# A new order of steps on every engine in a fused encoder block on eight cores

## What was changed

The lists of steps of all five engines are put in a new order. No function that a step calls is changed: the operations, their operands and the waits inside each step are the same. Parts of the diff, one for each place that the text speaks of ("..." stands for what is left out):

```diff
# SyncE, the first transfers
     tokens(0)
+    load_token_gain()
+    tokens(1)
+    tokens(2)
     load_identity()
-    tokens(1)
+    unit("x", 0, 0)
+    load_step_weights()
+    tokens(3)
+    load_taps()
     first_half()
-    tokens(2)
-    load_token_gain()
-    tokens(3)
-    unit("x", 0, 0)
...
# TensorE, the first steps
     turn_tokens(1)
-    project_early(0, 0)
+    project_early(1, 0)
     turn_tokens(2)
     turn_tokens(3)
-    project_early(1, 0)
+    project_early(0, 0)
...
# TensorE, the first group
+    running_sums()
+    project(0, 5)
+    turn_sums()
...
+    project(1, 2)
     states(0, 0)
-    project(1, 1)
     states(0, 1)
     correlate(0)
+    conv_turn(1, 0)
+    project(1, 3)
...
# TensorE, attention and memory keys
+    scores(0, 2)
     branch(3, 0)
+    scores(0, 4)
     branch(3, 1)
     turn_memory(0, 0)
     turn_memory(0, 1)
+    scores(0, 6)
     turn_memory(1, 0)
     turn_memory(1, 1)
-    scores(0, 2)
+    scores(1, 0)
     memory_keys(0, 0)
...
# ScalarE, the first steps
-    load_roots()
     token_squares(0)
     token_root(0)
     token_squares(1)
+    token_squares(2)
     token_root(1)
-    first_high(0)
-    token_squares(2)
+    first_high(1)
     high_tokens(0, 0)
...
     high_tokens(1, 3)
+    load_roots()
     high_tokens(1, 4)
...
# ScalarE, before the feed-forward part
+    high_turned("ffn", 0)
     resid_squares(2)
-    high_turned("ffn", 0)
...
# VectorE, the first group
-    running_sums()
     store_rows()
...
     log_decay(0)
+    running_sums()
+    convolve(1, 0)
...
# VectorE, before the feed-forward part
     add_cross(0)
+    scale_resid(2, 0)
     add_cross(1)
-    scale_resid(2, 0)
     scale_resid(2, 1)
```

More of the change, by code:

```diff
@@ L503, in sync_program @@
     load_sums(0)
-    unit("z", 1, 0)
     unit("x", 2, 0)
     unit("z", 1, 1)
-    load_sums(1)
+    unit("z", 1, 0)
     unit("wb", 0, 0)
     unit("wb", 0, 1)
-    load_branch_gain()
+    load_sums(1)
+    unit("x", 2, 1)
     unit("bc", 2)
-    unit("x", 2, 1)
+    unit("z", 2, 1)
     unit("z", 2, 0)
-    unit("x", 3, 0)
-    unit("z", 2, 1)
     unit("wb", 1, 0)
     load_sums(2)
+    unit("x", 3, 0)
+    unit("x", 3, 1)
     unit("wb", 1, 1)
-    unit("x", 3, 1)
     unit("bc", 3)
+    unit("z", 3, 1)
     unit("z", 3, 0)
-    unit("z", 3, 1)
+    unit("wb", 2, 0)
+    load_sums(3)
     unit("k")
-    unit("wb", 2, 0)
     unit("wb", 2, 1)
-    load_sums(3)
+    unit("gate", 0, 0)
     unit("v")
-    unit("gate", 0, 0)
     unit("gate", 0, 1)
+    unit("gate", 1, 0)
     unit("gate", 1, 1)
-    unit("gate", 1, 0)
     unit("gate", 2, 0)
+    load_memory_gain()
     unit("gate", 2, 1)
@@ L542, in sync_program @@
     unit("mk", 1)
+    unit("wa", 1)
+    unit("wa", 3)
+    unit("mk", 3)
+    unit("wa", 2)
     unit("wa", 0)
-    unit("wa", 1)
-    unit("mk", 3)
+    unit("wo", 0)
     load_gain("g_cross", 0)
-    unit("wa", 3)
-    unit("wa", 2)
     unit("mv", 0)
+    unit("wo", 2)
     unit("wo", 1)
-    unit("wo", 0)
-    load_resid()
-    unit("wo", 2)
     unit("wo", 3)
-    unit("wq", 0)
     unit("mv", 1)
     unit("wq", 1)
+    unit("wq", 0)
+    load_resid()
+    unit("mv", 2)
+    unit("mv", 3)
     unit("wq", 2)
     unit("wq", 3)
-    unit("mv", 3)
     unit("wc", 0)
-    unit("mv", 2)
+    unit("wc", 1)
+    unit("wc", 3)
     unit("wc", 2)
-    unit("wc", 1)
+    load_gain("g_ffn", 2)
+    unit("gu", 3, 1)
     unit("gu", 0, 0)
-    load_gain("g_ffn", 2)
     unit("gu", 0, 1)
-    unit("wc", 3)
-    unit("gu", 3, 1)
     unit("down", 1)
-    unit("gu", 1, 1)
+    unit("gu", 2, 0)
     unit("gu", 1, 0)
     unit("gu", 2, 1)
-    unit("gu", 2, 0)
+    unit("down", 0)
+    unit("gu", 1, 1)
+    unit("gu", 5, 0)
+    unit("gu", 4, 0)
     unit("down", 2)
-    unit("down", 0)
+    unit("gu", 3, 0)
+    unit("gu", 6, 1)
     unit("gu", 4, 1)
-    unit("gu", 3, 0)
+    unit("down", 4)
+    unit("down", 3)
+    unit("gu", 7, 1)
     unit("gu", 5, 1)
-    unit("gu", 4, 0)
-    unit("gu", 6, 1)
-    unit("gu", 5, 0)
     unit("gu", 6, 0)
-    unit("down", 3)
     unit("down", 6)
-    unit("gu", 7, 1)
-    unit("down", 4)
+    unit("down", 5)
     unit("gu", 7, 0)
-    unit("down", 5)
-    unit("down", 7)
     unit("gu", 8, 0)
@@ L593, in sync_program @@
     unit("gu", 9, 0)
+    load_gain("g_final", 4)
+    unit("gu", 10, 0)
+    unit("down", 7)
     unit("gu", 9, 1)
-    unit("gu", 10, 0)
     unit("gu", 10, 1)
     unit("down", 8)
+    unit("down", 10)
     unit("down", 9)
-    unit("down", 10)
-    load_gain("g_final", 4)
     store_result(0)
@@ L1012, in tensor_program @@
     conv_turn(0, 1)
-    turn_query(1)
-    project(0, 5)
-    running_sums()
[L1016 to L1020, removed]
+    running_sums()
+    project(0, 5)
+    turn_sums()
+    own_columns("z", 0, 0)
+    conv_turn(0, 2)
+    own_columns("z", 0, 1)
+    project(1, 0)
+    conv_turn(0, 3)
+    turn_query(1)
+    project(1, 1)
     conv_turn(0, 4)
-    project(1, 0)
+    project(1, 2)
     states(0, 0)
-    project(1, 1)
     states(0, 1)
     correlate(0)
+    conv_turn(1, 0)
+    project(1, 3)
+    states(0, 2)
+    project(1, 4)
+    conv_turn(1, 1)
     offsets(0, 0)
-    states(0, 2)
-    project(1, 2)
+    project(1, 5)
     offsets(0, 1)
[L1031 to L1034, removed]
     own_columns("z", 1, 0)
-    conv_turn(1, 1)
-    own_columns("z", 1, 1)
     conv_turn(1, 2)
@@ L1045, in tensor_program @@
     states(1, 0)
+    states(1, 1)
     branch(0, 0)
-    states(1, 1)
     branch(0, 1)
+    correlate(1)
     states(1, 2)
-    correlate(1)
     offsets(1, 0)
@@ L1055, in tensor_program @@
     project(2, 3)
+    diagonal(1)
     project(2, 4)
@@ L1058, in tensor_program @@
     project(2, 5)
+    conv_turn(2, 2)
+    turn_y(1)
     own_columns("z", 2, 0)
-    conv_turn(2, 2)
-    diagonal(1)
     conv_turn(2, 3)
     own_columns("z", 2, 1)
-    turn_y(1)
     conv_turn(2, 4)
     project(3, 0)
+    states(2, 0)
     project(3, 1)
-    states(2, 0)
+    correlate(2)
+    offsets(2, 0)
     branch(1, 0)
+    states(2, 1)
     branch(1, 1)
-    states(2, 1)
+    conv_turn(3, 0)
     states(2, 2)
     project(3, 2)
-    correlate(2)
-    offsets(2, 0)
+    project(3, 3)
     offsets(2, 1)
-    conv_turn(3, 0)
-    project(3, 3)
+    conv_turn(3, 1)
+    diagonal(2)
     project(3, 4)
-    conv_turn(3, 1)
+    conv_turn(3, 2)
     project(3, 5)
     own_columns("z", 3, 0)
-    conv_turn(3, 2)
-    diagonal(2)
     conv_turn(3, 3)
     own_columns("z", 3, 1)
+    conv_turn(3, 4)
     turn_y(2)
-    conv_turn(3, 4)
     keys(0)
     keys(1)
+    branch(2, 0)
+    branch(2, 1)
     states(3, 0)
-    branch(2, 0)
+    states(3, 1)
     correlate(3)
-    states(3, 1)
-    branch(2, 1)
+    offsets(3, 0)
     values(0)
     values(1)
+    states(3, 2)
     own_columns("gate", 0, 0)
-    states(3, 2)
+    diagonal(3)
+    offsets(3, 1)
     own_columns("gate", 0, 1)
-    offsets(3, 0)
-    offsets(3, 1)
     own_columns("gate", 1, 0)
-    diagonal(3)
     own_columns("gate", 1, 1)
     own_columns("gate", 2, 0)
+    scores(0, 0)
+    turn_y(3)
     own_columns("gate", 2, 1)
-    turn_y(3)
     own_columns("gate", 3, 0)
     own_columns("gate", 3, 1)
-    scores(0, 0)
+    scores(0, 2)
     branch(3, 0)
+    scores(0, 4)
     branch(3, 1)
@@ L1547, in scalar_program @@
     read_tile(0, 0)
-    read_tile(0, 1)
     unit("q", 0, 0)
-    unit("q", 0, 1)
-    silu(0, 0)
     copy_step_rows()
     rates()
-    read_turned(0, 0)
+    silu(0, 0)
+    read_tile(0, 1)
+    magnitudes()
+    unit("q", 0, 1)
     read_tile(0, 2)
-    magnitudes()
     unit("q", 1, 0)
@@ L1559, in scalar_program @@
     unit("q", 1, 1)
+    read_query(0)
     unit("bc", 0)
-    read_query(0)
+    read_turned_query(0)
+    unit("z", 0, 0)
+    read_turned(0, 0)
+    unit("z", 0, 1)
     silu(0, 1)
     read_query(1)
-    unit("z", 0, 0)
+    read_turned(0, 1)
     silu(0, 2)
     read_tile(0, 4)
-    unit("z", 0, 1)
-    read_turned(0, 1)
-    read_turned_query(0)
+    unit("x", 1, 0)
+    silu(0, 3)
+    unit("x", 1, 1)
     read_tile(0, 5)
[L1571 to L1578, removed]
     unit("bc", 1)
     read_z(0)
+    read_turned(0, 2)
+    silu(0, 4)
+    read_tile(1, 0)
+    read_turned(0, 3)
+    read_turned_query(1)
+    sum_decays()
+    decay(0)
     keep_own(0)
+    read_tile(1, 1)
     read_turned(0, 4)
-    read_tile(1, 0)
+    silu(0, 5)
+    silu(1, 0)
     read_states(0, 0)
[L1585 to L1588, removed]
     read_tile(1, 2)
     unit("z", 1, 0)
-    silu(1, 0)
-    read_tile(1, 3)
-    unit("z", 1, 1)
     silu(1, 1)
     read_turned(1, 0)
+    read_tile(1, 3)
+    read_states(0, 1)
+    read_turned(1, 1)
     read_tile(1, 4)
+    unit("z", 1, 1)
+    silu(1, 2)
+    silu(1, 3)
+    read_tile(1, 5)
+    silu(1, 4)
     unit("x", 2, 0)
[L1598 to L1601, removed]
     read_turned(1, 2)
-    silu(1, 4)
+    read_turned(1, 3)
+    keep_own(1)
     unit("wb", 0, 0)
     read_z(1)
-    read_turned(1, 3)
     unit("wb", 0, 1)
```

(294 more changed lines are left out.)

126 lines of the change are left out of this document (59 added, 67 removed).

## The computation

```python
def mixer_block(x, ...):
    u = rms_norm(x, norm_mix)
    q, k, v, z, xbc, dt_raw, gate_raw = jnp.split(u @ w_in, cuts, axis=-1)
    y_attn = windowed_gqa(q, k, v, attn_sink) @ w_br_attn
    y_ssm = ssd_branch(xbc, z, dt_raw, ...) @ w_br_ssm      # depthwise conv, silu, two scans, gated norm
    gates = sigmoid(gate_raw)
    return (gates[..., :D_MODEL] * y_attn + gates[..., D_MODEL:] * y_ssm) @ w_out

def trunk(x, mem, params):
    x = x + mixer_block(x, ...)
    x = x + cross_attention(x, mem, ...)                    # 4 heads into 256 memory tokens
    x = x + swiglu_ffn(x, ...)                              # hidden width 2816
    return rms_norm(x, norm_final)
```

## Where the time went without the edit

| | before |
|---|---|
| median of 3 runs | 544.92 us (544.0 to 545.14) |
| profiled execution's own time | 543.4 us |
| its span on the slowest core (core 3) | 541.6 us |
| spans of the eight cores | 533.1 to 541.6 us |
| PE busy | 504.7 us (93%) |
| DVE busy | 427.2 us (79%) |
| ACT busy | 349.0 us (64%) |
| POOL busy | 78.6 us (15%) |
| DMA read and written | 117.5 MB, mean 217 GB/s |

### One profiled run, no edit

One profiled execution on the slowest core, in us unless ns is written; L12 is line 12 of the kernel. 1 busy time (PEld: TensorE's weight loads), 2 busy tenths in 40 slices (PEclk: granted clock), 3 DMA queues, 4 the chain that ended last, 5 costly groups with the idle time before them and its releaser, 6 DMA issues.

```text
span 541.6 us, 6864 instructions; the slowest of 8 cores (533.1 to 541.6 us)
## 1 busy us (share of the span) xinstructions
PE 504.7 (93%) x2673; PEld 421.6 (78%) x2673; DVE 427.2 (79%) x459; ACT 349.0 (64%) x415; POOL 78.6 (15%) x78
## 2 busy tenths in 40 slices
PE   2799999889999899999999899999999989999995
PEld 2788786677778677888887799978889868888784
DVE  2687886899979978988897777367875588988995
ACT  3785684457846448557677657745757588777773
POOL 0111022621453433255000000000000000000000
PEclk9899999989999899999999799999999999999998
DMA  8952925539242855186789951178989899699961
GB/s 201 308 184 107 301 110 116 197 137 326 81 157 78 168 196 180 77 170 219 275 278 334 322 194 74 35 270 258 320 272 286 266 338 347 250 292 335 341 235 39
DMA packets 18672, 117.47 MB, mean 217 GB/s; under 512 B 2192, under 2 KB 2640, under 8 KB 5968
## 3 DMA queue, kind: packets, MB, share of 16 engines
q1 hardware_dynamic: 18640, 117.03, 67.3%
HBM read 116.47 MB, written 0.56 MB: 216 GB/s over the span
## 4 chain that ended last, share of the span: by engine, by line
PE 66%; DVE 13%; DMA 8%; issue 6%; ACT 4%; POOL 1%; SPq 0%; DVEq 0%; POOLq 0%; ACTq 0%
PE ps L371 19%; PE ps L375 18%; PE ps L374 18%; DVE work L2076 5%; DMA late<-w_all_dram 3%; DVE ring L353 2%; DMA late<-mem_dram 2%; PE ps L859 2%; ACT w_hi L347 2%; DMA work<-sums_dram 2%; PE ps L685 1%; DMA ring<-w_all_dram 1%; PE ps L844 1%; ACT work L1235 1%; PE ps L699 1%
## 5 line engine op out<-in xcount | busy, mean ns | idle before, releaser
L353 DVE TENSOR_TENSOR ring<-ring,w_hi 128x2048 fp32r<-128x2048 f32 x69 | 159.0, 2311 | 21.8 <-ACT w_hi L347 21.4
L347 ACT ACTIVATE w_hi<-ring 128x2048 fp32r<-128x2048 f32 x69 | 132.4, 1920 | 46.5 <-PE ps L375 30.9
L371 PE MATMUL ps<-tokens,w_hi 128*128 128x512 f32 (+2 forms) x288 | 105.0, 364 | 7.4 <-DVE ring L353 3.8
L374 PE MATMUL ps<-tokens,w_hi 128*128 128x512 f32 (+2 forms) x288 | 100.9, 350 | 0.0
L375 PE MATMUL ps<-tokens,ring 128*128 128x512 f32 (+2 forms) x272 | 96.6, 355 | 0.0
L1235 ACT ACTIVATE work<-ps 128x512 f32<-128x512 f32 (+3 forms) x88 | 47.3, 553 | 64.0 <-PE ps L375 27.7
L2076 DVE SCALAR_TENSOR_TENSOR work<-work,taps,work 128x512 f32<-128x512 f32 (+1 forms) x96 | 79.3, 829 | 3.7 <-POOL work L1863 1.0
L371 PEld LDWEIGHTS ps<-tokens,w_hi 128*128 128x128 f32 x288 | 56.8, 197 | 17.0 <-issue 8.2
L371 PE MATMUL ps<-w_hi,work 128*128 128x512 f32 x164 | 65.7, 400 | 1.8 <-DVE work L1974 1.8
L375 PE MATMUL ps<-w_hi,work 128*128 128x512 f32 x164 | 64.5, 393 | 0.0
L374 PEld LDWEIGHTS ps<-tokens,w_hi 128*128 128x128 f32 x288 | 56.7, 197 | 7.5 <-issue 1.2
(11 more groups left out here) (210 smaller groups left out, 855.0 us busy)
## 6 DMA issues: line engine op xcount, KB each, us to landing
ring<-w_all_dram SPq DMA_DIRECT2D x69, 1024.0 KB, 8.6
late<-w_all_dram SPq DMA_DIRECT2D x14, 1024.0 KB, 11.5
tokens<-w_all_dram SPq DMA_DIRECT2D x11, 1024.0 KB, 13.8
work<-sums_dram SPq DMA_DIRECT2D x8, 512.0 KB, 8.0
work<-w_all_dram SPq DMA_DIRECT2D x4, 1024.0 KB, 14.7
work<-x_all_dram SPq DMA_DIRECT2D x4, 512.0 KB, 9.2
ring<-w_all_dram SPq DMA_DIRECT2D x2, 512.0 KB, 10.6
late<-g_ssm_dram SPq DMA_DIRECT2D x1, 1024.0 KB, 8.7
```

The lines of the kernel that those rows point to most:

```text
L347: act.activation(m.w_hi[:, u % NR_HI], m.raw[SLOT[u]], ACT.Copy).then_inc(sem["w_hi_ready"], 1)
L353: dve.tensor_tensor(m.w_lo[SLOT[u]], m.raw[SLOT[u]], m.w_hi[:, u % NR_HI].bitcast(F32), ALU.subtract).then_inc(sem["w_lo_dve"], 1)
L371: mm = pe.matmul(out, l_hi, r_hi, start=start, stop=False)
L374: pe.matmul(out, l_hi, r_lo, start=False, stop=False)
```

## Expected

TensorE was taken to bound the kernel, busy 504.7 of 541.6 us, so only its 37 us of idling and clock losses could move. Terms +2 + 0 - 4 - 1.3 = -3.3 us gave 541.6 us, between 536 and 548.5.

## Timing with the edit

The edit saved 1.6% of the run time.

The kernel after takes 536.0 us (median of 5 runs, 532.9 to 539.0) against 544.5 us for the kernel before (median of 5 runs; the table above has the first three). The ratio is 0.984, with a 95% interval of 0.9812 to 0.9869: 1.6% or 8.5 us faster. In some executions the cores of a die run at a lower granted clock whatever the kernel, and take some per cent longer; the ratios here leave these out. The profiled execution took 532.85 us, its slowest core (core 7) 531.1 us; before it was 541.6 us on core 3.

A forecast was written before the change was run, and what follows sets the result against it.

The forecast's parts named there:

- The start: Start of the kernel, up to the first projection: later table load and slower low half against an earlier third tile, about 2 us lost.
- The table load: At the start: the square root's table load, 1.28 us, now probably falls behind the landing of the tokens.
- GpSimd's slower low half: At the start: the first projection also waits for GpSimd's low half, 2.5 us against 1.2 us on VectorE.
- The first group: First group: decay exponents come earlier, but the 3.9 us wait for group 1's first silu probably reappears at the states: 0.
- The clock: Behind the wait at the memory's turning: granted clock of 0.79 and 0.53 for 5 us each, 3.4 us of TensorE's time.
- The memory: Turning of the memory: score products fill the 1.9 us wait; with 3.4 us of clock 5.3 us, 4 taken as gain.
- Before the feed-forward part: Before the feed-forward part: first half scaled ahead of the second addition, removing most of a 1.4 us wait, 1.3 us gained.
- the other side: Group 0's states stall TensorE about 4 us more than the replaced wait, memory's clock gain fails: about 548 us.

## Looking back

### Why the gain was larger than predicted

The prediction was 541.6 us, 3 us of gain; 8.5 us were measured, and 536.0 us lies at the very edge of the stated range. The direction was right. What was not priced was the stage in which the four groups of channels are projected, about 60 to 260 us.

The main cause of the measured gain is that TensorE no longer waits in that stage for steps that VectorE and ScalarE reached late, and keeps its full clock there. Before, the slowest core waited 3.9 us at 106 us, 1.3 us at 130 us (up to 2.8 us on others) and 0.5 and 2.05 us at 183 us, and its granted clock was half for 3.4 us at 112 and again at 187 us. With the new order up to the memory alone the kernel ran at 0.9888 of the old time (about 6 us less). In it TensorE of the median core idles 1.3 us between 60 and 260 us instead of 7.9 us, and loses nothing there to a half clock instead of 3.4 us. That is 10.0 us; the start takes back about 0.7 us of it, and a wait of 1.0 us at 267 us, which only that kernel has, takes another part.

The medians of eight cores make the account. Up to the turning of the merged branches every order has done the same work:

| | merged branches turned, us | span, us |
|---|---|---|
| before | 370.0 | 538.2 |
| new order up to the memory | 361.6 | 529.5 |
| whole new order | 355.4 | 525.1 |

So 8.4 us come from the start and the four groups, 6.2 us from the memory and the attention, and 1.5 us are given back behind them (370.0 - 355.4 = 14.6 against 538.2 - 525.1 = 13.1). Of the 6.2 us, 1.0 us is the wait at 267 us that only the middle kernel has, so the two parts are nearer to 9.4 and 5.2 us. The time follows the slowest core, which gained less than the median (541.6 - 531.1 = 10.5 us in the profiled executions).

Point by point:

- **The start, which the prediction made 2 us slower: too much.** The first projection began at a median of 16.2 us instead of 15.0 us. The table load did fall behind the landing of the tokens (1.28 us at 6.12 us), but two squares were through sooner. TensorE's first wait now ends with the identity's transfer (11.0 us), which the prediction had not seen. GpSimd's slower low half ended the wait just before the first projection, as predicted, on four cores (0.9 to 1.6 us). At the step sizes, which stand one half projection (8 x 0.353 = 2.8 us, three products to each step) earlier in the new list, the cores are at 28.0 us instead of 30.3 us, so only about 0.5 us of the loss is left. The Trainium skill (ScalarE: Activation LUTs, What ACT_TABLE_LOAD costs) gives about 1283 ns for a table load; the trace agrees, with 1.28 us.
- **The first group, "the 3.9 us wait probably reappears at the states: 0": the step that failed.** The wait did not reappear. The prediction saw that the running sums' trip through memory would start earlier but not by how much. It started 8.5 us earlier, VectorE began the exponents at 85.5 instead of 96.0 us and idled 2.3 instead of 6.2 us for the trip, and what the states need was ready 2.2 us before TensorE came to them. With this trip alone made earlier, in an otherwise old kernel, the wait at 106 us was gone on all cores.
- **The waits at 128 and 183 us, which were not in the sum at all: failed too.** They stood in the list of waits only as 4.3 us for VectorE's low parts, in four places, and I priced only the single longest rows. In each TensorE waited for the low part of a weight unit, listed behind VectorE's steps of the group (at 183 us after 0.5 us for VectorE's gated rows). With the sums' early trip alone they were left standing; the new order of the whole stage removes the first and most of the second. Which of its swaps does it was not tested one by one.
- **The clock, which was priced at the memory and nowhere else.** Two stretches of half clock in the group stage went on the slowest core; one came, behind the new wait at 174 us. Of the Trainium skill, TensorE: Matmul & The Clock Gate, Part 1: The HAM clock gate, names the two levels, 1.2 and 2.4 GHz; the profiled executions of both kernels agree, with a granted clock of 0.5 or 1.0.
- **The memory, where 5.3 us were seen and 4 us counted: right in kind, a little small.** The scores fill the 1.9 us wait and the clock stays at 1.00. Around the memory and attention the new order gained 3.4 and 5.9 us alone (two cores) and about 5.2 us on top of the group stage. The clock's part of it was not the same on all cores: before, the fall behind these waits cost 3.4 us on six cores, 1.7 us on one and nothing on one.
- **Before the feed-forward part, 1.3 us: right in size, half by another route.** The 1.4 us wait for the scaled rows became two, 0.25 and 0.67 us, so 0.5 us was gained: the second half still has to be added and scaled before it can be turned. The 0.8 us wait behind it, for the low part of the turned rows, fell to 0.1 us, which the prediction did not name. A new wait for a weight's low part at 387 us (1.6 us, 0.9 to 1.8 us on the cores) takes this back.
- **On the other side, not seen: a weight unit listed behind transfers that wait.** In the new order TensorE waits 3.5 us at 174 us on the slowest core and is at half clock for 3.4 us behind it. The unit that ScalarE needs there is listed behind another unit, which waits until 157.1 us for its buffer, and behind the load of the sums. With this one transfer put back ahead of both, the wait is gone on all cores, and the kernel ran at 0.9782 instead of 0.984 of the old time. With the new list of transfers and the old lists of the engines, the load of the sums itself waited, until 174.4 us, and TensorE's wait was 8.8 to 14.6 us long. The Trainium skill (DMA: Bandwidth & Descriptors, Anatomy of one DMA) says that a semaphore wait happens on the issuing sequencer before dispatch; the trace agrees: in the kernel after the unit went out at 158.5 us, although its buffer was free at 142.6 us.

### What to carry to other kernels

- In lists of fixed order, price every wait of the engine that bounds the kernel, also the short ones that the view adds up over several places, and add to each what the granted clock loses behind it: here gaps of 2 to 4 us cost 1.7 to 3.4 us more on most cores, and nothing on some.
- Look for the round trip (here sums stored and loaded again) that many lists stand behind, and price the engine's idling at its end: here VectorE idled 3.3 to 6.2 us for it, and the steps behind that made TensorE wait up to 3.9 us.
- A transfer that waits for a computation, be it for its data or for its buffer, holds up every transfer listed behind it: here one unit was held back for 16 us. List the loads whose buffers are free ahead of it, and reorder the transfers together with the engines: the same transfer order was part of a faster kernel with the new engine lists and made a wait of 9 to 15 us with the old ones.

### What the runs showed of the hardware

I had not expected so little idleness to cost the clock. On core 0 of the kernel with the new order up to the memory, waits of 0.5 and 1.8 us, with eight turns between them, were followed by 6.8 us at half clock; before, the 0.5 and 2.05 us at 183 us were followed by 3.4 us of it. Nor does the length of a wait settle it: 1.4 us at 66 us on core 1 of the kernel after was followed by 6.8 us at half clock, and 1.7 us at 223 us on core 7 of the kernel with one transfer put back by none. At the memory, before, waits of 0.6 and 1.8 us on core 6 were followed by none, and 0.5 and 1.8 us on core 2 by 6.8 us. So part of the spread between cores of one execution comes from here, and what a gap will cost in clock could not be read from its length.
